# A change to the first feed-forward of a one-layer decoder step on eight cores: products and low parts on VectorE, three tiles begun together, 516 token columns

### What does this kernel compute?

```python
def _layer(h, pos, h0_re, h0_im, ckv_past, krope_past, p):
    h = h + 0.5 * _swiglu(_rms(h, p['g_ffn1']), p['w_ffn1_gate'], p['w_ffn1_up'], p['w_ffn1_down'])
    mix, ckv, krope, hT_re, hT_im = _mixer(_rms(h, p['g_mix']), pos, h0_re, h0_im, ckv_past, krope_past, p)
    h = h + mix
    h = h + 0.5 * _swiglu(_rms(h, p['g_ffn2']), p['w_ffn2_gate'], p['w_ffn2_up'], p['w_ffn2_down'])
    return h, (ckv, krope, hT_re, hT_im)

def _swiglu(x, w_gate, w_up, w_down):
    return (jax.nn.silu(x @ w_gate) * (x @ w_up)) @ w_down
```

### What does the change do?

- The columns are 516 without padding, in two parts of 256 and 260, which lie next to each other across the border of two PSUM banks; a tile is read from PSUM as one run of 516.
- The first three weight tiles are begun together: chunks 0 and 1 of each, then 2 and 3, then 4 to 7. Their loads alternate with those of x on the same queue. Two small places in the hidden tiles' room hold the third tile's parts. The constants are loaded behind them.
- GpSimd clears a blank tile, and TensorE multiplies it with itself 12 times before the first products (512 columns), and 4 times behind each of the first two chunks (256 columns).
- VectorE does all products of gate and up and their low parts; GpSimd keeps the gathers and tables.
- The input weights of the S5 branch are built in eight pieces of three operations, one beside each down tile of block 1, instead of four of six and a marker.

```diff
-PAD = 4
+PAD = 0
 TOK = SEQ + DEC_SEQ + PAD
-HALF = TOK // 2
+BANK = 512
+CUT = BANK // 2
+PARTS = ((0, CUT), (CUT, TOK))
...
+TOGETHER = 3
+AHEAD = 6
+WARM, FILL = 12, 4
...
-    T4 = TOK * 4
+    T4 = -(-TOK * 4 // 32) * 32
...
+    w_hi2 = at("w_hi2", [WCH, P], FR, rh + 4 * T4)
+    w_lo2 = at("w_lo2", [WCH, P], FR, rh + (max(BLOCKS) + 4) * T4)
+    high = [w_hi[:, 0], w_hi[:, 1], w_hi2]
+    low = [w_lo[:, 0], w_lo[:, 1], w_lo2]
...
+    blank = at("blank", [BANK], FR, rt + 6 * T4)
...
-        return d[:, t % 2, :, 0:HALF]
+        return across(d[:, t % 2, :, :])
+
+    def across(ap):
+
+        return ap.rearrange("p b n -> p (b n)")[:, CUT:CUT + TOK]
...
-        first = a["w_gu1"][0].rearrange("p (c n) -> p c n", n=P)
-        load(gains[:, :], a["gains"], S.gains_in)
-        load(raw[:, 0, 0:4, :], first[:, 0:4, :], S.raw_first)
-        load(raw[:, 0, 4:8, :], first[:, 4:8, :], S.raw_in0)
-        slot(1, a["w_gu1"][1], WCH)
+        first = a["w_gu1"][0:TOGETHER].rearrange("t p (c n) -> p t c n", n=P)
+        load(raw[:, 0, 0:2, :], first[:, 0, 0:2, :], S.raw_first)
+        load(h[:, 1:2, :], a["x"][:, 1:2, :], S.x_in1)
+        load(raw[:, 1:TOGETHER, 0:2, :], first[:, 1:TOGETHER, 0:2, :], S.raw_pairs)
+        load(h[:, 2:4, :], a["x"][:, 2:4, :], S.x_in2)
+        load(raw[:, 0:TOGETHER, 2:4, :], first[:, :, 2:4, :], S.raw_fours)
+        load(h[:, 4:6, :], a["x"][:, 4:6, :], S.x_in3)
+        load(raw[:, 0, 4:8, :], first[:, 0, 4:8, :], S.raw_in0)
+        load(h[:, 6:8, :], a["x"][:, 6:8, :], S.x_in4)
+        for t in range(1, TOGETHER):
+            load(raw[:, t, 4:8, :], first[:, t, 4:8, :], sem["raw_in%d" % t])
+        slot(3, a["w_gu1"][3], WCH)
         load(ones[:, :], a["ones"], S.ones_in)
         load(lane[:, :], a["lane"], S.ones_in)
-        slot(2, a["w_gu1"][2], WCH)
-        slot(3, a["w_gu1"][3], WCH)
+        for t in range(NRAW, AHEAD):
+            slot(t, a["w_gu1"][t], WCH)
...
-                if s >= NRAW:
+                if s >= AHEAD:
...
-        for i, (c0, c1) in enumerate(X_PARTS):
-            nc.scalar.dma_start(h[:, c0:c1, :], a["x"][:, c0:c1, :]).then_inc(sem["x_in%d" % i], 16)
-        act.wait_ge(S.root_cell, 1)
+        nc.scalar.dma_start(h[:, 0:1, :], a["x"][:, 0:1, :]).then_inc(S.x_in0, 16)
+        nc.scalar.dma_start(gains[:, :], a["gains"]).then_inc(S.gains_in, 16)
+
+        def first_x(i):
+
+            act.wait_ge(sem["x_in%d" % i], 16)
+            for k in range(*X_PARTS[i]):
+                scaled_hi(x_hi[:, k, :], h[:, k, :], G_FFN1 + k)
+
+        def first_hi(t, c0, c1):
+            nc.scalar.copy(high[t][:, c0:c1, :], raw[:, t, c0:c1, :]).then_inc(S.hi_first, 1)
+
+        def rest_hi(t):
+            act.wait_ge(sem["raw_in%d" % t], 16)
+            nc.scalar.copy(high[t][:, 4:8, :], raw[:, t, 4:8, :]).then_inc(S.hi_done, 1)
+
+        act.wait_ge(S.root_cell, 2)
         nc.scalar.activation(silu[:, 0, 0:1], silu[:, 0, 0:1], ACT.Sqrt)
         act.wait_ge(S.gains_in, 16)
-        for k in range(KC):
-            for i, (c0, c1) in enumerate(X_PARTS):
-                if k == c0:
-                    act.wait_ge(sem["x_in%d" % i], 16)
-            scaled_hi(x_hi[:, k, :], h[:, k, :], G_FFN1 + k)
-            if k == 0:
-                act.wait_ge(S.raw_first, 16)
-                nc.scalar.copy(w_hi[:, 0, 0:4, :], raw[:, 0, 0:4, :]).then_inc(S.hi_first, 1)
-            if k == 2:
-                act.wait_ge(S.raw_in0, 16)
-                nc.scalar.copy(w_hi[:, 0, 4:8, :], raw[:, 0, 4:8, :]).then_inc(S.hi_done, 1)
-        split_hi(1)
-        for k in range(KC):
+        first_x(0)
+        act.wait_ge(S.raw_first, 16)
+        first_hi(0, 0, 2)
+        first_x(1)
+        act.wait_ge(S.raw_pairs, 16)
+        first_hi(1, 0, 2)
+        first_hi(2, 0, 2)
+        square(N_FFN1, 0, h[:, 0, :])
+        square(N_FFN1, 1, h[:, 1, :])
+        first_x(2)
+        act.wait_ge(S.raw_fours, 16)
+        first_hi(0, 2, 4)
+        first_hi(1, 2, 4)
+        first_hi(2, 2, 4)
+        first_x(3)
+        square(N_FFN1, 2, h[:, 2, :])
+        square(N_FFN1, 3, h[:, 3, :])
+        rest_hi(0)
+        first_x(4)
+        rest_hi(1)
+        for k in range(4, KC):
             square(N_FFN1, k, h[:, k, :])
+        rest_hi(2)
...
-                    if b or i or r == 0:
+                    if t >= TOGETHER:
                         split_hi(t + 2, t + 1)
                     if t == 0:
+                        split_hi(3, 2)
                         root(N_FFN1, D_MODEL)
-                        split_hi(3, 2)
+                        split_hi(4, 3)
...
+        nc.gpsimd.memset(blank[:, :].bitcast(FP), 0.0).then_inc(S.root_cell, 1)
         nc.gpsimd.memset(silu[:, 0, 0:1], 1.0).then_inc(S.root_cell, 1)
         nc.gpsimd.memset(mags[:, :, 0:1], 0.0).then_inc(S.mags_done, 1)
         f, t = 0, 0
         for b, nb in enumerate(BLOCKS):
 
             for j in range(nb - 1):
...
-                pool.wait_ge(S.silu_done, f + j + 1)
-                pool.wait_ge(S.evac, t + 2 * j + 2)
-                nc.gpsimd.tensor_tensor(hid[:, j % 2, :], silu[:, j % 2, :], up[:, j % 2, :], ALU.mult).then_inc(S.hid_done, 1)
                 pool.wait_ge(S.hidh_done, f + j + 1)
-                nc.gpsimd.tensor_tensor(hid_lo[:, j, :], hid[:, j % 2, :], hid_hi[:, j, :].bitcast(FP), ALU.subtract).then_inc(S.hidl_done, 1)
...
+        def input_weights(s, x):
+
+            if s == 0 and x == 0:
+                dve.wait_ge(S.s5_in, 80)
+            k_re, k_im = (kpow[:, CH - 1 - s, i, :].rearrange("p (j o) -> p j o", o=1).to_broadcast([P, ST, 32]) for i in range(2))
+            w = w_in5[:, :, x, 32 * s:32 * s + 32]
+            nc.vector.tensor_tensor(w, b_in[:, x], k_re, ALU.mult)
+            link(nc.vector.tensor_tensor(w_tmp[:, x], b_in[:, 1 - x], k_im, ALU.mult))
+            ins = nc.vector.tensor_tensor(w, w, w_tmp[:, x], ALU.add if x else ALU.subtract)
+            if x:
+                ins.then_inc(S.w_state, 1)
...
-        def first_lo(c0, c1, done, inc):
-            dve.wait_ge(done, 1)
-            nc.vector.tensor_tensor(w_lo[:, 0, c0:c1, :], raw[:, 0, c0:c1, :], w_hi[:, 0, c0:c1, :].bitcast(FP), ALU.subtract).then_inc(inc, 1)
-
-        for k in range(KC):
-            scaled_lo(k, G_FFN1, 0)
-            if k == 0:
-                first_lo(0, 4, S.hi_first, S.lo_first)
-            if k == 2:
-                first_lo(4, 8, S.hi_done, S.lo_done)
-        split_lo(1)
-        for k in range(1, KC):
+        def first_lo(t, c0, c1, n):
+            dve.wait_ge(S.hi_first, n)
+            nc.vector.tensor_tensor(low[t][:, c0:c1, :], raw[:, t, c0:c1, :], high[t][:, c0:c1, :].bitcast(FP), ALU.subtract).then_inc(S.lo_first, 1)
+
+        def rest_lo(t):
+            dve.wait_ge(S.hi_done, t + 1)
+            nc.vector.tensor_tensor(low[t][:, 4:8, :], raw[:, t, 4:8, :], high[t][:, 4:8, :].bitcast(FP), ALU.subtract).then_inc(S.lo_done, 1)
+
+        def first_sum(k):
             dve.wait_ge(S.sq_done, k + 1)
             if k >= 2:
                 dve.wait_ge(S.sum_done, k - 1)
             nc.vector.tensor_tensor(m_sum[:, :], m_sq[:, 0, :] if k == 1 else m_sum[:, :], m_sq[:, k % 2, :], ALU.add).then_inc(S.sum_done, 1)
 
+        scaled_lo(0, G_FFN1, 0)
+        first_lo(0, 0, 2, 1)
+        scaled_lo(1, G_FFN1, 0)
+        first_lo(1, 0, 2, 2)
+        first_lo(2, 0, 2, 3)
+        first_sum(1)
+        scaled_lo(2, G_FFN1, 0)
+        scaled_lo(3, G_FFN1, 0)
+        first_lo(0, 2, 4, 4)
+        first_lo(1, 2, 4, 5)
+        first_lo(2, 2, 4, 6)
+        scaled_lo(4, G_FFN1, 0)
+        scaled_lo(5, G_FFN1, 0)
+        first_sum(2)
+        first_sum(3)
+        rest_lo(0)
+        scaled_lo(6, G_FFN1, 0)
+        scaled_lo(7, G_FFN1, 0)
+        rest_lo(1)
+        for k in range(4, KC):
+            first_sum(k)
+        rest_lo(2)
+
+
+        def hidden_low(i, n):
+
+            dve.wait_ge(S.hidh_done, n + 1)
+            nc.vector.tensor_tensor(hid_lo[:, i, :], hid[:, i % 2, :], hid_hi[:, i, :].bitcast(FP), ALU.subtract).then_inc(S.hidl_done, 1)
 
         s, f = 0, 0
         for b, nb in enumerate(BLOCKS):
             for i in range(nb):
                 for r in range(2):
                     t = s + 2 * i + r
-                    split_lo(t + 2)
+                    if t != 1:
+                        split_lo(max(t + 2, TOGETHER))
                     if t == 0:
                         inverse(N_FFN1, rstd)
+                    if i >= 1 and r == 0:
+                        hidden_low(i - 1, f + i - 1)
                     dve.wait_ge(S.tile_done, t + 1)
                     if i >= 2 and r == 0:
                         dve.wait_ge(S.silu_done, f + i - 1)
                     if i >= 2 and r == 1:
                         dve.wait_ge(S.hid_done, f - b + i - 1)
-                    nc.vector.tensor_tensor(halves((gate, up)[r][:, i % 2, :]), e[:, 2:4, 0:HALF] if t == 2 else dtile(t), halves(rstd[:, :]), ALU.mult
```

(104 more changed lines are left out.)

2 lines of the change are left out of this document (1 added, 1 removed).

### What did one profiled run look like?

How to read it: one execution, slowest core, us unless ns; L and a number is a source line. 1 busy time by engine, 2 the same in 40 slices (tenths; PEclk the granted TensorE clock), 3 DMA queues, 4 the chain that set the end, 5 groups by cost and what they waited for, 6 DMA issues and landing times. The chain is left out here.

```text
span 688.7 us, 12179 instructions; the slowest of 8 cores (682.4 to 688.7 us)
## 1 busy us (share of the span) xinstructions
PE 651.0 (95%) x5134; PEld 565.7 (82%) x5134; DVE 405.0 (59%) x559; ACT 291.3 (42%) x442; POOL 197.4 (29%) x240
## 2 busy tenths in 40 slices
PE   3999999999998999989999999997889989999996
PEld 3899999999998999989999999995664556555553
DVE  3833356333379633336533467899854457988886
ACT  4632242232221222221222355945343346977774
POOL 0032209974578155659511142013000000000000
PEclk9999999999999999999999999999989999999999
DMA  8632223368885368733331254229999779999991
GB/s 227 208 117 83 70 73 121 103 176 239 241 223 155 120 173 230 203 115 101 100 93 46 61 139 125 61 70 297 331 307 288 248 233 311 324 317 337 344 339 38
DMA packets 36894, 127.14 MB, mean 185 GB/s; under 512 B 5340, under 2 KB 14044, under 8 KB 29352
## 3 DMA queue, kind: packets, MB, share of 16 engines
q1 hardware_dynamic: 33288, 115.31, 55.3%
q0 software_dynamic: 2816, 8.92, 4.1%
q10 hardware_dynamic: 736, 2.15, 1.1%
HBM read 117.05 MB, written 9.30 MB: 183 GB/s over the span
## 5 line engine op out<-in xcount | busy, mean ns | idle before, releaser
L943 DVE TENSOR_TENSOR w_lo<-raw,w_hi 128x1024 fp32r<-128x1024 f32 (+2 forms) x81 | 96.9, 1196 | 174.0 <-ACT w_hi L501 161.6
L1438 PE MATMUL d<-x_hi,w_hi 128*128 128x260 f32 x784 | 160.1, 286 | 12.0 <-DVE w_lo L1054 8.6
L1438 PE MATMUL d<-x_hi,w_lo 128*128 128x260 f32 x784 | 158.9, 284 | 0.0
L1438 PE MATMUL d<-x_lo,w_hi 128*128 128x260 f32 x784 | 158.7, 284 | 0.0
L501 ACT CAST w_hi<-raw 128x1024 fp32r<-128x1024 f32 (+2 forms) x82 | 76.9, 938 | 151.2 <-PE d L1438 151.0
L1438 PEld LDWEIGHTS d<-x_hi,w_hi 128*128 128x128 f32 x784 | 122.0, 190 | 13.0 <-DVE w_lo L1054 8.6
L1196 DVE TENSOR_TENSOR p_lo<-ring,p_hi 128x1024 fp32r<-128x1024 f32 (+1 forms) x102 | 119.6, 1218 | 19.5 <-ACT p_hi L633 19.3
L1438 PEld LDWEIGHTS d<-x_hi,w_lo 128*128 128x128 f32 x784 | 121.8, 190 | 0.0
L1438 PEld LDWEIGHTS d<-x_lo,w_hi 128*128 128x128 f32 x784 | 121.7, 190 | 0.0
L633 ACT CAST p_hi<-ring 128x1024 fp32r<-128x1024 f32 (+1 forms) x102 | 99.8, 1039 | 24.3 <-DMA ring<-w_g 17.5
L1438 PE MATMUL d<-hid_hi,w_hi 128*128 128x260 f32 x352 | 72.7, 288 | 6.4 <-DVE w_lo L943 5.9
(11 more groups left out here) (350 smaller groups left out, 881.4 us busy)
## 6 DMA issues: line engine op xcount, KB each, us to landing
ring<-w_gu SPq DMA_DIRECT2D x22, 1024.0 KB, 11.5
raw<-w_gu SPq DMA_DIRECT2D x43, 512.0 KB
ring<-w_d SPq DMA_DIRECT2D x11, 1024.0 KB, 12.5
raw<-w_d SPq DMA_DIRECT2D x24, 384.0 KB
kv_here<-stage SPq DMA_DIRECT2D x32, 256.0 KB, 3.3
ring<-w_g SPq DMA_DIRECT2D x8, 1024.0 KB, 13.8
kk<-kv_here SPq DMA_DIRECT2D x4, 1024.0 KB, 13.8
vv<-kv_here SPq DMA_DIRECT2D x4, 1024.0 KB, 22.9
```

What stands on the lines that cost most here:

```text
L943: nc.vector.tensor_tensor(w_lo[:, s % 2, 0:n, :], raw[:, s % NRAW, 0:n, :], w_hi[:, s % 2, 0:n, :].bitcast(FP), ALU.subtract).then_inc(S.l ...
L1438: ins = mm(out[:, b, :], w[:, pos, k, :], x[:, k, b * HALF:(b + 1) * HALF], start=k == 0 and x is xh and w is w_hi, stop=k == nk - 1 and w ...
```

### What were the times without the change?

| what | us |
|---|---|
| time, median of 3 runs | 692.26 (690.01 to 693.68) |
| time of the profiled execution | 690.5 |
| its span, slowest core (4) | 688.7 |
| spans of the eight cores | 682.4 to 688.7 |
| TensorE matmuls busy | 651.0 (95%), 5134 |
| VectorE busy | 405.0 (59%) |
| ScalarE busy | 291.3 (42%) |
| GpSimd busy | 197.4 (29%) |
| granted TensorE clock, by core | 0.986 to 0.991 |

### What was predicted before the run?

The prediction took TensorE to bound the kernel in the first feed-forward, with the beginning also on the path. Its terms summed as 692.3 - 7 - 2.9 - 1 = 681.4 us; it predicted 681.5 us, range 677 to 688.

### Did it help?

The edit saved 1.4% of the run time.

The changed kernel took 682.22 us (median of 4 runs, 681.66 to 683.98). The kernel before, timed beside it, took 692.97 us, and 692.26 us on its own record. The ratio is 0.9863, with a 95% interval of 0.9824 to 0.9903: 9.5 us, or 1.4%, faster. (One of the four executions behind 692.97 took 722.80 us, in a slower state of the chip; the ratio leaves it out.) The slowest core's span is 679.7 us instead of 688.7.

The account below looks back on a forecast made before the run.

Parts of the forecast that it names:

- TensorE bounds, and the end shifts with it: First feed-forward, 30 to 270 us: TensorE is busy 236.05 of 240 us, and the later stages shift with it.
- The beginning gives 7 us: Start of the kernel, to the third tile's end: 25.5 us instead of near 32.4, so 7 us less.
- the 32.4 us that I had for the kernel before: Beginning of the kernel before: the forecast's estimate of when its third weight tile ends.
- the time of the first loads: Beginning: products could start near 5.5 us; x and three weight tiles, 3.7 MB at about 235 GB/s, land near 17 us.
- blank products lift the clock for the real ones: Beginning: blank products fill TensorE's idle time and should lift the clock early, from 0.43 us a product; no separate gain given.
- 516 columns give 2.9 us: TensorE's products: 516 columns instead of 520 remove 1.7 ns of 240 ns, over about 1,740 products 2.9 us.
- Moving the products is off the path: First feed-forward: moving gate-by-up products and low parts to VectorE adds about 25 us to a half-idle engine, off the path.
- Smaller pieces of the state weights give 1 us: TensorE's 6.1 us of waits for low parts should shrink by about 1 us with state weights made in smaller pieces.
- the rival in which VectorE, now doing every product, delays the next weights at each pair: 22 gate and up pairs: 0.6 us delay each, small beginning pieces late, about 695 us; chance of slower 0.03.

### Why was the prediction right, and which of its steps were not?

**The outcome.** 681.5 us was predicted and 682.2 measured; the kernel became 1.4% faster. The main cause is the new beginning: with the old one put back into the changed kernel, the ratio to the kernel before went from 0.9885 to 0.9950 (on two chips, each against the kernel before on the same chip; on the chip of the 0.9950 the changed kernel without its blank products stood at 0.9878), and TensorE needed 77.07 us instead of 72.50 from its first product to the first down tile (72.16 us where the change was first timed). The second cause is the columns. A third, a stall behind GpSimd's gathers, is shown, but on five of eight cores only, and its size in the whole is not. As medians of the cores, TensorE gained 5.5 us between its first product and the first down tile, of which 0.6 to 0.8 us are columns, and 4.9 us from there to the end of the first feed-forward. Nothing came after it (225.72 and 225.63 us to the end), so what TensorE gained there arrived at the end: the mean of the eight spans fell by 10.2 us, the slowest by 9.0.

**TensorE bounds, and the end shifts with it: right.** It was busy for 98% of the time between 30 and 270 us before and for 99% after.

**The beginning gives 7 us: too much, and two of its steps were wrong.** The prediction had the first product at 5.5 us and the third tile's end at 25.5. On core 4 it came at 8.17 us (8.59 before), and the third tile ended at 28.8 us instead of 33.4 (its begin at 27.65 us and 24 products of 0.24), 4.6 us earlier; the 32.4 us that I had for the kernel before was 1 us short. The step that failed was the time of the first loads. The first high part of x started at 6.3 us on that core and at 7.9 us on the slowest, after waiting 3.1 and 4.8 us for a load of 18.5 KB, the gains of the norm. It isn't that load by itself: with it sent first, the wait was for the piece of x in its stead and the first product came 0.7 us later still in the median. A first product at 5.5 us asks that both have landed by 3.6 us, as 1.9 us lie between the first high part of x and the first product (6.26 and 8.17 us on core 4). That the loads asked for at once share the transfers, and so land together near 7 us, fits both orders but was not shown by itself.

The other wrong step was that blank products lift the clock for the real ones. They did lift it: on core 0 the first real products stand 0.24 us apart. But TensorE idled for 1.7 to 3.6 us between the blanks and the first weights, and on six of eight cores the granted clock went back to 1.2 GHz at 7.8 to 10.4 us: on three of them shortly before the first real product, on three when it had begun. It rose again at 11.2 to 15.8 us; with no blanks it rose at 11.6 to 14.8 us. With no blanks at all, the ratio to the kernel before was 0.9878, against 0.9885 with them, and the stretch from the first product to the first down tile 0.5 to 0.8 us shorter. Where the clock held, on cores 1 and 3, that stretch was about 1 us shorter than on the others (71.3 and 71.0 against 72.1 to 73.3 us). So the blanks that fill the wait may give something and the eight between the products cost it again; they were only left out together. The Trainium skill ("TensorE: Matmul & The Clock Gate", section "What's actually happening") has the lower clock as the default, which activity lifts. The trace agrees: without blanks, core 0 ran from 8.45 to 12.46 us at 0.43 us a product, and then at 0.24.

What the beginning does give is unbroken work. One piece of x is used for three tiles, so TensorE doesn't stop again in the beginning after its first product. Before, it stopped 2.5 us for the third chunk of x, kept the slow pace until 17 us instead of 12, and stopped 0.7 us ahead of the fourth tile for a bank that VectorE had not yet emptied. VectorE emptied it late because the reciprocal of the root, 3.4 us long, stood ahead. The fourth tile now goes into free banks. The kernel before, core 4, TensorE's stop and VectorE's rows:

```profile
14.05 0.80 PE L1438 MATMUL d<-x_hi,w_hi 128*128 128x260 f32 x2 [2.49 <-DVE x_lo L947]
...
28.36 3.40 DVE L952 RECIPROCAL rstd<-rms 128x520 f32<-128x520 f32 x1 [0.77 <-ACT rms L516]
...
33.55 0.69 DVE L1083 TENSOR_TENSOR up<-d,rstd 128x520 f32<-128x520 f32 x1
```

With the whole beginning put back the same waits return (1.7 and 0.7 us on core 3 of that run). How the 4.6 to 4.9 us are shared among these three is read from the rows and was not shown by single runs.

**516 columns give 2.9 us: right in kind, too small.** I took 1.7 ns a product; in proportion, 4 of 520 columns in 240 ns are 1.8. Twelve gate and up tiles with 520 columns took 69.28 us (halves of 260) or 69.31 us (256 and 264), with 516 columns 68.48: 2.8 to 2.9 ns a product. The down tiles of block 0 gave 0.19 us on 144 products, 1.3 ns each. Summed over the stretches, with 0.6 to 0.8 us for the first 12 tiles, that is about 3.6 us. In the projections after the feed-forward it gave only 0.1 us where proportion says 0.3; why is not shown.

**Moving the products is off the path: wrong on some cores. Smaller pieces of the state weights give 1 us: too much, and most of the waits that went were others.** In the kernel before, TensorE stopped right ahead of the first down tile of block 2 on five of eight cores: 2.7 us on core 4, 1.6 on core 0, 0.2 to 0.4 on cores 1, 2 and 6, and not at all on cores 3, 5 and 7. In the changed kernel it does so on none. This is the kernel before, core 4, timeline:

```profile
294.98 0.94 POOL L865 DMA_INDIRECT stage<-kr_src,rope_rows  x1 [0.30 <-issue]
295.93 1.32 POOL L877 TENSOR_TENSOR hid<-silu,up 128x520 f32<-128x520 f32 x1
297.29 0.63 ACT L569 CAST hid_hi<-hid 128x520 fp32r<-128x520 f32 x1 [9.69 <-POOL hid L877]
297.82 0.83 ACT L501 CAST w_hi<-raw 128x768 fp32r<-128x768 f32 x1
297.99 1.28 POOL L879 TENSOR_TENSOR hid_lo<-hid,hid_hi 128x520 fp32r<-128x520 f32 x1 [0.74 <-ACT hid_hi L569]
298.68 1.41 DVE L943 TENSOR_TENSOR w_lo<-raw,w_hi 128x768 fp32r<-128x768 f32 x1 [9.22 <-ACT w_hi L501]
300.80 0.77 PE L1438 MATMUL d<-hid_hi,w_hi 128*128 128x260 f32 x2 [2.66 <-DVE w_lo L943]
```

GpSimd issues eight gathers of key rows, 1.25 us apart. Its product of gate and up comes behind them, ScalarE waits 9.7 us for it, and the weights of the first down tile stand behind that in ScalarE's queue; TensorE stops for 2.66 us. In the changed kernel, same core, the weights no longer wait for GpSimd:

```profile
282.85 0.95 POOL L910 DMA_INDIRECT stage<-kr_src,rope_rows  x1 [0.30 <-issue]
283.71 0.84 ACT L522 CAST w_hi<-raw 128x768 fp32r<-128x768 f32 x1 [1.33 <-PE d L1510]
284.10 0.94 POOL L910 DMA_INDIRECT stage<-kr_src,rope_rows  x1 [0.30 <-issue]
284.58 0.96 DVE L985 TENSOR_TENSOR w_lo<-raw,w_hi 128x768 fp32r<-128x768 f32 x1 [2.86 <-ACT w_hi L522]
```

With the products put back on GpSimd in the changed kernel, the stop came back on three of eight cores, 0.35 to 0.48 us long, and nowhere else did a wait for weights come back. The whole time was not told apart (0.9897 against 0.9885). The low part of the weights ran for 1.4 us instead of 0.96 in both kernels while GpSimd was computing.

The median of the 12 gate and up tiles of block 2 says more than this: 71.05 us before, where 69.28 is what they take without a stall, so 1.8 us are gone. That number mixes two things. On cores 5, 6 and 7 of the kernel before, the stretch was longer by 5.3, 1.8 and 2.2 us, most of it in other stops, in the middle of the last gate and up tiles, for which the profile names no releaser, and partly with a lower clock. The changed kernel has such stops too, on cores 0, 1 and 3 (1.0, 4.8 and 2.4 us). Which cores they fall on moves the median, and no run shows that the change removes them. The stop ahead of the down tile by itself made the stretch 0 to 2.8 us longer, by core, 0.45 us in the median.

I had read the engine's busy time (122.75 of 240 us) as proof of slack. It is the order inside the queue that counted. The other half of that step held: the rival in which VectorE, now doing every product, delays the next weights at each pair did not come, as the 12 tiles of block 1 took 68.48 us with the products on either engine.

The 6.1 us of waits for low parts, of which I expected 1 us to go, became 2.0. But 2.7 of the 4.1 us that went were the stop of core 4 above. In the down tiles of block 1, where the smaller pieces of the state weights are made, these waits fell from 3.3 to 2.0 us on core 4 and from 2.7 to 2.0 on core 7, and the tiles took 37.56 us instead of 37.85, of which about 0.2 us are what the columns gave in block 0. With 520 columns they took 37.70 us. So the pieces gave 0.1 to 0.2 us. They were not tried alone.

That VectorE takes 0.70 us for a product and GpSimd 1.31 was right, and did not matter where neither is waited for. The Trainium skill ("GPSIMD Engine Reference", section "Elementwise — side-by-side cycle accounting") gives a ratio of 1.96 for an addition of 2,048 columns; the trace has 1306 to 701 ns, or 1.86, at 520.

**The sum.** Predicted: 7 + 2.9 + 1 = 10.9 us. By stretches: about 4.8 for the beginning without its columns, 3.6 for the columns, 1.8 for block 2's gate and up tiles, of which the stall behind the gathers is about 0.5, and 0.15 for block 1: 10.4 us. The differences of the stretches up to the own tokens add up to 10.6. The largest term was 2.2 us too high and the rest together 1.7 us too low, and over 1 us of that rest is a difference between cores that the change isn't shown to make. So that the total was so close is in part luck.

### What carries over to other kernels?

At the beginning of a kernel, count how long the work is unbroken once it has begun, and how many tiles a landed piece feeds; here that gave 4.6 to 4.9 us with an unchanged first product, while 20 blank products, 12 ahead and eight between, gave nothing together. An engine that is half idle can still hold up the critical one when a short operation stands in its queue behind a row of slow issues, so look at what is ahead of an operation in its own queue and not at the busy share. Look at such a stall core by core: here it was 2.7 us on one core and nothing on three, and the median of the stretch held another effect as well. When a load is named as what ended a wait, swap it with its neighbour before you trust the name.

### What did the runs show of the hardware?

- Four columns fewer in a product of two matmuls saved 2.8 ns, where their share of the 240 ns is 1.8; in the down tiles it was 1.3 ns, and parts of 256 and 264 took 3.2 ns a product of a down tile more than 256 and 260 (34.72 against 34.26 us on 144), where halves of 260 took 1.3 more.
- The 12 blank products raised the granted clock to 2.4 GHz at 4.4 to 7.1 us, by core. After 1.9 to 3.6 us of idle time behind them it was 1.2 GHz on six cores while real products were running (on core 4 from 8.3 to 11.7 us), and rose again. On two cores, with 1.7 and 2.1 us of idle time, it held.
- With weights late, TensorE's next product started 0.71 us after the low part of the weights was finished, on core 4 of the kernel before (300.09 to 300.80 us) as on core 2 with the products back on GpSimd (290.43 to 291.14).
- In every kernel one to three cores lost 1 to 9 us in the gate and up tiles of block 2, near 280 to 300 us, partly with a drop of the clock, in stops for which the profile names no releaser. They stand about where GpSimd issues the gathers of key rows; that these cause them is not shown, and their cause stays open.
